# Six small reorderings in a three-layer model kernel: a weight panel's engine, the index picks, the head sums, the attention operands, and the z stage's blocks and waits

## The diff under test

A panel's low half moves from VectorE to GpSimd (panel 24). All picks are done two parts per step, in steps 19 to 24, where before those of blocks 6 and 7 took a step for each part. The sums of squares of two heads are issued after the first half of a query panel and no longer in the middle of its second half. GpSimd makes the second half of the next head's low query at unit 6 and no longer at unit 7, and both halves of the second key at head 2. The row blocks of the first z panel go in order, where block 3 came last. After z, TensorE waits for ScalarE's whole mark of the stage ahead of the first gate matmuls and no longer behind them, and ScalarE waits for the last z stores ahead of its sums.

```diff
--- before.py
+++ after.py
@@ -1267,8 +1267,6 @@
         gated(m, 0)
         dve_panel(k, 20 + m)
     for m in range(4):
-        if m == 3:
-            dve_panel(k, 24)
         gated(m, 1)
     k.mark("ev_glu")
 
@@ -1654,7 +1652,7 @@
         for m in range(4):
             pool.wait_ge(*at("ssm_hi", m, half))
             G.tensor_tensor(E.SL[:, m, hs], E.GA[:, m, hs], E.SH[:, m, hs].bitcast(F32), ALU.subtract).then_inc(*up("ssm_lo", m, half))
-            if half and m > 2:
+            if half and m > 1:
                 pool_panel(k, 22 + m)
     k.mark("ev_glu")
     for t in range(2):
@@ -1908,9 +1906,6 @@
 
         self.norms = [8, 0, 1, 2, 3, 4, 5, 6, 7, 9]
 
-        self.picks = {19: [(2, 0), (2, 1)], 20: [(3, 0), (3, 1)], 21: [(4, 0), (4, 1)], 22: [(5, 0), (5, 1)],
-                      23: [(6, 0)], 24: [(6, 1)], 25: [(7, 0)], 26: [(7, 1)]}
-
         self.bms = [k.tile(H0 + 4 * KB * i, [1024]) for i in range(2)]
         self.strips = [k.tile(H0 + o * KB, [1024]) for o in (20, 8)]
         self.pr = [k.tile(H0 + o * KB, [1024]) for o in (24, 28, 12)]
@@ -2071,8 +2066,9 @@
         for half in range(2):
             bank = k.bank(O.proj.take("oq", m, half))
             pe.wait_ge(*O.proj.freed("oq", m, half))
-            middle = (lambda: sum_squares(m - 2, m - 1)) if m in (2, 4, 6) and half else None
-            pe_half(k, f"oq{m}", half, bank, middle=middle).then_inc(*up("head_ps", m, half, also=[done(f"oq{m}")] if half else ()))
+            pe_half(k, f"oq{m}", half, bank).then_inc(*up("head_ps", m, half, also=[done(f"oq{m}")] if half else ()))
+            if m in (2, 4, 6) and half == 0:
+                sum_squares(m - 2, m - 1)
 
     def norm(n):
 
@@ -2331,8 +2327,9 @@
                 norm(n, half)
         if u == 18:
             settle()
-        for b, part in O.picks.get(u, ()):
-            pick(b, part)
+        if 19 <= u < 25:
+            for part in range(2):
+                pick(u - 17, part)
 
     def s1(n, b):
         nk, i = 128 * (b + 1), 8 * n + b
@@ -2651,12 +2648,12 @@
             s0(*O.units[i + 1])
         if i >= 7 and O.units[i - 7][1] % 4 == 3:
             s3(O.units[i - 7][0], O.units[i - 7][1] // 4)
-        if i + 1 < len(O.units) and O.units[i + 1][1] in (5, 7):
-            n, half = O.units[i + 1][0], O.units[i + 1][1] // 7
+        if i + 1 < len(O.units) and O.units[i + 1][1] in (5, 6):
+            n, half = O.units[i + 1][0], O.units[i + 1][1] - 5
             if n < 7:
                 query_low(n + 1, half)
-            if n in (2, 3) and half == 0:
-                key_low(1, n - 2)
+            if n == 2:
+                key_low(1, half)
     k.mark("od_att")
     pool_out(k, "oo", "ln0", lambda: k.marks(pool, "od_att"))
     k.mark("odd")
@@ -2959,7 +2956,7 @@
     for h in range(2):
         for i in range(4):
             name = f"z{h}{i}"
-            for b in (0, 1, 2, 4, 5, 6, 7, 3) if (h, i) == (0, 0) else range(8):
+            for b in range(8):
                 if i == 0:
                     B.bank(h, b).take("z", h, b)
                     pe.wait_ge(*B.bank(h, b).freed("z", h, b))
@@ -2969,9 +2966,7 @@
             if i < 3:
                 ins.then_inc(*up("wide_panel", name, also=[done(name)]))
     k.mark("se_z")
-    for b in range(4):
-        if B.bank(1, b)[("z", 1, b)] == 0:
-            pe.wait_ge(*at("z", 1, b))
+    k.marks(pe, "se_z", ("act",))
 
     def pre(c, g):
         cs = slice(128 * c, 128 * c + 128)
@@ -3029,7 +3024,6 @@
     for m, half in B.front:
         cgate(m, half)
         if (m, half) == (0, 0):
-            k.marks(pe, "se_z", ("act",))
             sums()
     for c, g in B.units:
         pre(c, g)
@@ -3479,6 +3473,8 @@
         act_panel(k, after(f"z{h}3"))
     taps.room(2)
     k.mark("se_z")
+    for n in range(10, 16):
+        act.wait_ge(*at("z_out", n))
 
     def sums():
         act.wait_ge(*at("cv_tap", 4, 30))
@@ -3550,8 +3546,6 @@
             act.wait_ge(*at("sd_hide", 1))
             A.activation(k.sums.rearrange("p i c n -> p (i c n)"), k.bank(B.one[("sum",)])[:, 0:384], ACT.Exp).then_inc(*up("sd_ex", also=[("free", "se_one", "sum")]))
     k.marks(act, "se_z", ("pe", "dve", "pool"))
-    for n in range(10, 16):
-        act.wait_ge(*at("z_out", n))
     for c, g in B.units:
         two = before((c, g), 2, 2)
         pre(c, g)
```

## The computation

```python
def even_layer(h, ...):   # attention with sinks, and s5_mixer:
    h = y @ glu_w + glu_b
    return h[..., :W] * jax.nn.sigmoid(h[..., W:])
...
def dsa_attention(q, k, v, qi, ki, wi, rel_bias):      # odd layer
    rel = relu(einsum(qi, ki) * IDX_DIM ** -0.5)
    score = where(causal, einsum(rel, wi), NEG_INF)
    _, idx = lax.top_k(score, topk)                    # 256 keys of each row
    ...                                                # softmax over the picked keys
...
proj = jnp.einsum('bld,de->ble', h, w_in[i])           # second block
xs, z, bm, cm, dt_raw, glu, cgate = jnp.split(proj, SPLITS, axis=-1)
y = ssd_chunked(xh, dt, a, bm_c, cm_c)
yz = (y + d_skip * xh) * jax.nn.silu(z)
...
u = causal_depthwise_conv(u, conf_conv_w[i], conf_conv_b[i])   # 31 taps
y_conf = jax.nn.silu(layer_norm(u)) * jax.nn.silu(cgate)
```

## Where the time went without the edit

| | |
|---|---|
| time, median of three | 1959.67 us (1959.19 to 1961.06) |
| the profiled execution | 1961.06 us, span 1959.5 us |
| mean granted TensorE clock | 0.995 of full speed |
| busy | TensorE 1909.4 us (97%), VectorE 1437.5 (73%), ScalarE 868.8 (44%), GpSimd 626.5 (32%) |
| chain that ended last | PE 56%, DVE 30%, ACT 4%, issue 4%, DMA 3%, POOL 2% |

### One profiled run, no edit

How to read it: one execution, slowest core, us unless ns; L and a number is a source line. 1 busy time by engine, 2 the same in 40 slices (tenths; PEclk the granted TensorE clock), 3 DMA queues, 4 the chain that set the end, 5 groups by cost and what they waited for, 6 DMA issues and landing times.

```text
span 1959.5 us, 24269 instructions
## 1 busy us (share of the span) xinstructions
PE 1909.4 (97%) x9186; PEld 1515.1 (77%) x9186; DVE 1437.5 (73%) x2197; ACT 868.8 (44%) x1479; POOL 626.5 (32%) x445
## 2 busy tenths in 40 slices
PE   8999999999999999999999999999999999999998
PEld 6777766788648778888788787788888877777886
DVE  7668778613179999566357799899999987684629
ACT  6343276334356772576413233444224554352421
POOL 3455400462201123576654000000003773235422
PEclk9999999999999999999999999999999999999999
DMA  7322341352510122111343211111123223455302
GB/s 279 123 66 79 102 152 33 130 184 91 131 46 22 55 66 86 65 66 44 121 148 119 76 55 53 48 62 54 65 102 128 93 76 147 156 196 200 118 33 86
DMA packets 71276, 193.73 MB, mean 99 GB/s; under 512 B 11054, under 2 KB 20431, under 8 KB 70648
## 3 DMA queue, kind: packets, MB, share of 16 engines
q1 hardware_dynamic: 71016, 192.18, 28.7%
q10 hardware_dynamic: 144, 0.00, 0.0%
HBM read 148.72 MB, written 46.71 MB: 100 GB/s over the span
## 4 chain that ended last, share of the span: by engine, by line
PE 56%; DVE 30%; ACT 4%; issue 4%; DMA 3%; POOL 2%; SPq 0%; DVEq 0%; ACTq 0%; POOLq 0%
PE psum L279 52%; DVE m L3144 11%; DVE m L2229 5%; PE psum L282 4%; DMA m<-in_w 2%; DVE m L3165 2%; DVE m L332 2%; POOL m L323 2%; ACT m L314 1%; DVE m L3324 1%; DVE m L3282 1%; DVE m L3315 1%; ACT m L2454 0%; DVE m L2256 0%; DVE m L973 0%
## 5 line engine op out<-in xcount | busy, mean ns | idle before, releaser
L279 PE MATMUL psum<-m,m 128*128 128x512 f32 (+7 forms) x8386 | 1833.6, 388 | 25.5 <-DVE m L332 11.6
L279 PEld LDWEIGHTS psum<-m,m 128*128 128x128 f32 (+2 forms) x8386 | 1431.6, 186 | 399.6 <-issue 92.6
L323 POOL TENSOR_TENSOR m<-m,m 128x1024 fp32r<-128x1024 f32 (+1 forms) x112 | 284.6, 2546 | 959.2 <-ACT m L314 959.0
L3144 DVE SCALAR_TENSOR_TENSOR m<-m,m,m 128x1024 f32<-128x1024 f32 x240 | 311.8, 1301 | 6.3
L314 ACT ACTIVATE m<-m 128x1024 fp32r<-128x1024 f32 (+2 forms) x158 | 165.0, 1048 | 335.8 <-PE psum L279 182.5
L282 PE MATMUL psum<-m,m 128*128 128x128 f32 x784 | 109.9, 276 | 15.9 <-ACT m L1468 6.6
L282 PEld LDWEIGHTS psum<-m,m 128*128 128x128 f32 x784 | 87.9, 141 | 31.2 <-ACT m L1468 8.6
L2229 DVE TENSOR_SCALAR_CACHE_REDUCE m<-m,m 128x896 bf16<-128x896 f32 (+4 forms) x130 | 102.8, 848 | 1.1
L2637 POOL TENSOR_TENSOR m<-m,m 128x384 f32<-128x384 f32 (+5 forms) x48 | 72.8, 1539 | 51.9 <-DVE m L2352 48.2
L2454 ACT ACTIVATE m<-m,m 128x1024 bf16<-128x1024 f32 (+1 forms) x62 | 64.1, 1035 | 26.5 <-DVE m L2256 26.5
L332 DVE TENSOR_TENSOR m<-m,m 128x1024 fp32r<-128x1024 f32 (+1 forms) x46 | 55.1, 1198 | 26.3 <-ACT m L314 26.2
(11 more groups left out here) (322 smaller groups left out, 1679.3 us busy)
## 6 DMA issues: line engine op xcount, KB each, us to landing
m<-in_w SPq DMA_DIRECT2D x156, 512.0 KB, 3.5
scr_hscr<-m SPq DMA_DIRECT2D x4, 2048.0 KB, 6.6
m<-scr_hscr SPq DMA_DIRECT2D x4, 2048.0 KB, 11.0
scr_turned<-scr_strip SPq DMA_DIRECT2D x8, 575.5 KB, 12.6
m<-in_x SPq DMA_DIRECT2D x4, 1024.0 KB, 7.9
scr_gscr<-m SPq DMA_DIRECT2D x16, 256.0 KB, 4.2
m<-in_x SPq DMA_DIRECT2D x2, 2048.0 KB, 8.1
m<-scr_turned SPq DMA_DIRECT2D x8, 512.0 KB, 4.5
```

What stands on the lines that cost most here:

```text
L279: return self.nc.tensor.matmul(out, lhsT, rhs, start=start, stop=stop, skip_group_check=True)
L323: k.nc.gpsimd.tensor_tensor(lo, raw, hi.bitcast(F32), ALU.subtract).then_inc(*k.up("w_lo", i))
L3144: V.scalar_tensor_tensor(o, u[:, j:j + 1024], w[:, j:j + 1], o, ALU.mult, ALU.add).then_inc(*up("cv_tap", m, j))
```

## Measured

Run time went up by 0.82%.

| | before | after |
|---|---|---|
| time, median | 1959.45 us (1959.19 to 1961.06) | 1976.93 us (1975.1 to 1978.25) |
| ratio after to before | | 1.0082, 95% interval 1.0069 to 1.0095 |
| the profiled execution | 1961.06 us, span 1959.5 | 1975.67 us, span 1974.1 |
| busy, TensorE | 1909.4 us | 1910.3 us |
| busy, VectorE, ScalarE, GpSimd | 1437.5, 868.8, 626.5 us | 1433.0, 869.1, 622.8 us |

The kernel became slower by 17.5 us by the medians, 16.1 us by the ratio (0.0082 of 1959). No engine has more than 1 us more to do; the engines wait for each other more. The page's chain of waits of the kernel after, by engine, has 60% on TensorE where it had 56%, 25% on VectorE (30%) and 4% on GpSimd (2%).

A forecast was written before the change was run, and what follows sets the result against it. The prediction took TensorE's waits near the path that sets the end, summed by stretch: 1.7 + 2.5 + 1 + 2.5, about 7.7 us, giving 1967.4 us. It predicted 1967.0 us, range 1961.5 to 1973.0, with chance 0.82 of slower.

The forecast's parts named there:

- four delays: GLU weight panel, index picks, attention and z stage: TensorE delays of 1.7, 2.5, 1 and 2.5 us, about 7.7 us together.
- Attention: Attention masks: a 1.3 us low half between GpSimd's last two in seven heads, mostly covered by TensorE's value matmuls; +1 us.
- The sums of squares: Query panels: issuing the heads' sums of squares earlier was taken to cost zero.
- The z stage: First z panel and gate matmuls: TensorE waits about 2.4 us for an eviction and 1.5 us for the mark; +2.5 us taken.
- The discount: z stage: ScalarE's exponential waits 3.40 us for VectorE's taps, so that side absorbs most; +2.5 us taken.
- The weight panel: GLU stage: panel 24's low half on GpSimd ends near 382.6, TensorE needs it near 380.9; +1.7 us.
- The picks: Gate projection: whole picks 6 and 7 done earlier hold back norms TensorE waits for; +2.5 us, not 6 us.
- The strongest way to the other side: After each stage: VectorE-bound stretches absorb delays, attention is released sooner; 1959 us; chances 0.14 same, 0.04 faster.

## Looking back

### Why the direction was right and the size was not

The forecast was slower by 7 to 8 us, a sum of four delays that TensorE would meet, with a fifth taken as zero; it became slower by 17.5 us (16.1 us by the ratio). **The main cause: in five places an engine's order was changed so that something now stands ahead of what TensorE needs next, or TensorE itself waits sooner, and each place adds to the end, as a wait of TensorE and often as a dip of its clock behind the wait.** With one part of the change at a time the kernel took 5.3 us more for the attention operands, 4.5 us for the z stage, 2.7 us for the weight panel, 2.2 us for the picks and 2.2 us for the sums of squares (ratios 1.0027, 1.0023, 1.0014, 1.0011, 1.0011, each with an interval of about 0.0009 either way). That is 16.9 us, beside 16.1 for the whole.

- **Attention was the step that failed most: forecast +1 us, measured 5.3 us** (interval 3.5 to 7.2). The forecast saw rightly that a 1.3 us low half would stand between GpSimd's last two masks, and took it that TensorE's value matmuls would cover the late mask. What it left out is that VectorE works in order: while it waits for the mask, the evictions queued behind it wait too, and TensorE's transposes need those. With this part alone VectorE's waits on the masks went from 2.5 to 11.7 us in total, and TensorE's waits for VectorE's evictions in the stage from 3.8 to 8.0 us (7.9 with the whole change). The other 1.6 us or so of the stage came with one half-clock stretch in each profile (0.55 over 3.0 us with the whole change).
- **The sums of squares were taken as zero; that was wrong.** With them alone the kernel took 2.2 us more (interval 0.4 to 3.9). TensorE stops for ScalarE's squares with half a query panel less done, 12 matmuls or 2.7 us: it waits 1.98 us near 642 us where it had waited 1.36 us near 712 us, which is 0.6 us lost. In the profile of the whole change the half clock behind that pause adds 1.5 us: the same 546 matmuls take 123.23 us, and 121.68 us with the sums alone.
- **The z stage was forecast at +2.5 us and measured at 4.5 us** (interval 2.7 to 6.1). The two waits were right in size: 2.13 us ahead of row block 3 (forecast 2.4) and 1.63 us at the wait for ScalarE's whole mark (forecast 1.5). The discount that the forecast took off them came out in size, in part by luck: it was to come from the side of ScalarE's exponential, where TensorE's wait of 0.29 us is gone, but most of it is a later wait of 1.04 us for VectorE, which the forecast had not named. What was missing is the clock: behind the first pause it was 0.51 for 3.5 us. With nine matmuls of no use to fill the pause the clock stayed at 1.00 and the stretch was 1.6 us shorter, 303.6 us and not 305.2, where the kernel before took 301.0 us: +2.6 us, as forecast, without the dip.
- **The weight panel was forecast at +1.7 us and measured at 2.7 us** (interval 1.0 to 4.5). TensorE's wait is 2.3 us: GpSimd's operation ahead of the panel's low half took 2.08 us, and the forecast had kept the 1.54 us of before. In the profile of the whole change the half clock behind the wait adds 1.6 us, which with this part alone did not happen in its profile.
- **The picks were forecast at +2.5 us and measured at 2.2 us** (interval 0.4 to 3.9), and 2.8 us by the stretch in the trace: TensorE waits 0.84 and 1.51 us for the delayed norms. That term was right, and so was its reason for not taking the slow durations of before: the last pick's product took 1.28 us, not 3.44, once it ran ahead of GpSimd's work.

A dip of the clock was worth about 1.6 us in four pairs of stretches in which one kernel had it and another had not (158.0 to 156.4 us, 215.9 to 214.4, 111.9 to 110.3, 305.2 to 303.6). Not every dip costs that: with the attention operands, the sums or the z stage's part alone the profile has one more dip than the kernel before, near 1125 us, and that stretch is as long as before (215.9 to 216.0 us). The forecast had no term for the clock. The mean granted clock of all executions was 0.9961 before and 0.9941 after. An estimate from these two: 0.0020 of 1960 us is 3.9 us of TensorE's work, so about a quarter of the loss is clock. The rest is waits: by the stretches without their dips 2.2 us for the weight panel, 0.6 for the sums, 2.8 for the picks, 4.1 for the attention and 2.6 for the z stage, 12.3 us in all, where the forecast's terms made 7.7. With the 3.9 us of the estimate that is 16.2 us, beside the measured 16.1. How often a given pause brings a dip stays open.

The strongest way to the other side, that VectorE-bound stretches would take back each delay, did not come: the stretches behind the GLU and ahead of the z stage were shorter by 1.6 and 1.5 us, but by two clock dips that were not there, and not by slack.

### What to carry to other kernels

Ask of an operation moved earlier in an engine's order what it now stands ahead of, and follow the second step: the engine that waits holds up everything queued behind that wait, here evictions that a third engine needed. Where TensorE is nearly always busy, a delay on another engine is not covered just because a long group of matmuls lies beside it; look for the transposes and restarts behind the group. Price a TensorE pause of 2 us as the pause and a possible dip of the clock behind it.

### What the runs showed of the hardware

- After TensorE pauses of about 2.0 to 2.3 us the granted clock fell to the lower level in several places (0.57 over 3.6 us, 0.59 over 3.9, 0.52 over 3.5); where two kernels differ in one dip, the stretch differs by 1.6 us in four pairs, and not at all near 1125 us. The same pause of 2.3 us left the clock at 1.00 in another kernel's execution, and so did the same pause of 1.98 us. A dip also came without a pause: in the kernel before the profile has TensorE busy without a break from 517 to 529 us, and the clock was 0.63 over 3.0 us from 523 us on.
- A VectorE TENSOR_SCALAR on 128 x 2 fp32 numbers, 0.17 us elsewhere, took 2.27 us: it started 0.14 us after a GpSimd TENSOR_TENSOR of 2.39 us and ended with it. With the sums of squares alone it started 1.69 us after one and took 0.73 us. The Trainium skill's "GPSIMD Engine Reference", section "Specifications", says that GpSimd's interfaces to SBUF are shared with VectorE and names two-port VectorE instructions among those that contend. These two cases agree with sharing; that the mode is what matters was not tried.
